# Norm scales and first tile in halves, last squares added by TensorE, and 24 unread products ahead of each norm's first product

**Trace summary.** One profiled execution on the slowest core, in us unless ns is written; L12 is line 12 of the kernel. 1 busy time (PEld: TensorE's weight loads), 2 busy tenths in 40 slices (PEclk: granted clock), 3 DMA queues, 4 the chain that ended last, 5 costly groups with the idle time before them and its releaser, 6 DMA issues.

```text
span 2719.4 us, 43278 instructions
## 1 busy us (share of the span) xinstructions
PE 2551.4 (94%) x18670; PEld 2388.0 (88%) x18670; DVE 1060.3 (39%) x1596; ACT 706.5 (26%) x1571; POOL 1211.2 (45%) x700
## 2 busy tenths in 40 slices
PE   8999999998898899999899999999998988999997
PEld 7978977997898799999898799679988977999997
DVE  6441222478543341221373321324786244212223
ACT  2053133135322430011122422321353134110111
POOL 4412520555465245565543034225554732555652
PEclk9999999999999899999999999999999998999998
DMA  5412410330243123333334123103202421233332
GB/s 172 134 33 87 109 42 17 79 89 22 81 134 94 34 69 87 87 92 86 86 96 127 40 80 94 42 24 86 74 24 95 141 78 32 78 88 92 86 86 64
DMA packets 354533, 214.59 MB, mean 79 GB/s; under 512 B 22316, under 2 KB 347240, under 8 KB 353704
## 3 DMA queue, kind: packets, MB, share of 16 engines
q1 hardware_dynamic: 320488, 179.73, 23.2%
q10 hardware_dynamic: 33856, 32.10, 3.8%
HBM read 196.09 MB, written 15.71 MB: 78 GB/s over the span
## 4 chain that ended last, share of the span: by engine, by line
PE 84%; DVE 9%; ACT 3%; issue 3%; POOL 0%; DMA 0%; ACTq 0%; SPq 0%; DVEq 0%; POOLq 0%
PE psum L719 20%; PE psum L717 20%; PE psum L718 20%; PE psum L788 2%; PE psum L827 2%; PE psum L729 2%; PE psum L1110 1%; PE psum L998 1%; DVE square_sum_and_rs L2020 1%; PE psum L747 1%; PE psum L921 1%; PE psum L748 1%; PE psum L749 1%; PE psum L762 1%; PE psum L764 1%
## 5 line engine op out<-in xcount | busy, mean ns | idle before, releaser
L650 POOL CAST w_hi<-w_raw 128x1024 fp32r<-128x1024 f32 x318 | 338.9, 1066 | 1344.7 <-PE psum L719 1165.9
L652 POOL TENSOR_TENSOR w_lo<-w_raw,w_hi 128x1024 fp32r<-128x1024 f32 x318 | 809.9, 2547 | 25.5
L717 PE MATMUL psum<-h_hi,w_hi 128*128 128x272 f32 x2720 | 794.2, 292 | 3.1 <-DVE U L1831 1.8
L719 PE MATMUL psum<-h_hi,w_lo 128*128 128x272 f32 x2720 | 792.4, 291 | 0.0
L718 PE MATMUL psum<-h_lo,w_hi 128*128 128x272 f32 x2720 | 787.8, 290 | 0.0
L717 PEld LDWEIGHTS psum<-h_hi,w_hi 128*128 128x128 f32 x2720 | 517.2, 190 | 6.5 <-DVE U L1831 2.0
L718 PEld LDWEIGHTS psum<-h_lo,w_hi 128*128 128x128 f32 x2720 | 517.8, 190 | 0.7 <-issue 0.5
L719 PEld LDWEIGHTS psum<-h_hi,w_lo 128*128 128x128 f32 x2720 | 516.5, 190 | 0.0
L717 PE MATMUL psum<-r_hi,w_hi 128*128 128x272 f32 x1696 | 492.1, 290 | 6.8 <-DVE hE L2114 3.3
L719 PE MATMUL psum<-r_hi,w_lo 128*128 128x272 f32 x1696 | 494.1, 291 | 0.0
L718 PE MATMUL psum<-r_lo,w_hi 128*128 128x272 f32 x1696 | 489.7, 289 | 0.0
(11 more groups left out here) (380 smaller groups left out, 3616.9 us busy)
## 6 DMA issues: line engine op xcount, KB each, us to landing
w_raw<-in_w_in SPq DMA_DIRECT2D x116, 512.0 KB, 3.8
w_raw<-in_w_up SPq DMA_DIRECT2D x64, 512.0 KB, 4.0
w_raw<-in_w_down SPq DMA_DIRECT2D x64, 512.0 KB, 4.0
w_raw<-in_w_branch SPq DMA_DIRECT2D x24, 512.0 KB, 3.4
w_raw<-in_w_out SPq DMA_DIRECT2D x16, 512.0 KB, 4.0
x_kept<-x SPq DMA_DIRECT2D x2, 2176.0 KB, 8.3
x<-x_kept SPq DMA_DIRECT2D x2, 2176.0 KB, 8.8
fKc<-in_cache_fox_k ACTq DMA_DIRECT2D x4, 1024.0 KB, 8.0
```

The source lines that it names most:

```text
L650: nc.gpsimd.tensor_copy(w_hi[:, at % SPLIT, :], raw[:, at % RAW, :]).then_inc(high_split, 1)
L652: nc.gpsimd.tensor_tensor(w_lo[:, at % SPLIT, :], raw[:, at % RAW, :], w_hi[:, at % SPLIT, :].bitcast(F32), ALU.subtract).then_inc(weights ...
L717: pe.matmul(dst, whi[:, k, :], hi[:, k, c0:c1], start=k == 0, stop=False)
L719: last = pe.matmul(dst, wlo[:, k, :], hi[:, k, c0:c1], start=False, stop=k == kt - 1)
```

**Old kernel.**

| what | value |
|---|---|
| time of three runs, median (lowest to highest) | 2720.0 us (2716.92 to 2720.11) |
| the profiled execution: its own time, its span | 2721.17 us, 2719.4 us |
| TensorE busy with matmuls | 2551.4 us, 94% of the span |
| VectorE, ScalarE, GpSimd busy | 1060.3 us, 706.5 us, 1211.2 us |
| mean granted TensorE clock | 0.966 of full speed |
| share of TensorE in the chain that ended last | 84% (VectorE 9%, ScalarE 3%) |

**Reference program.**

```python
def rmsnorm(x, g):
    y = x * rsqrt(mean(x * x, axis=-1) + EPS)
    return y * g

h = rmsnorm(x, g_norm[0])                      # norm 0
...                                            # three kinds of attention/recurrence, merged
x = x + rmsnorm(merged @ w_out, g_norm[1])     # norm 3
h = rmsnorm(x, g_norm[2])                      # norm 4
qx = h @ w_xq
...                                            # attention into 256 memory tokens
x = x + rmsnorm(ox @ w_xo, g_norm[3])          # norm 5
h = rmsnorm(x, g_norm[4])                      # norm 6
u = square(relu(h @ w_up)) @ w_down
x = x + rmsnorm(u, g_norm[5])                  # norm 7
```

**Modification.** There are four parts. `rs_of` takes Ln and Exp of each half in turn at norms 3, 5 and 7, and signals each. The first tile of `x` is handled in two halves in `post`, `x_low`, `x_parts` and `norm_products` (`UNITS`: nine units in place of eight tiles), its square still whole. At norms 3, 5 and 7 VectorE adds squares 0 to 6 alone, and TensorE adds the last tile's squares with two more products by ones. `norm_products` issues 24 matmuls of 272 columns, which nothing reads, between its waits for bank and weights and its wait for the first low part; it runs at norms 0, 4 and 6, so six times in all.

```diff
+WARM = 24
...
+        UNITS = [(0, slice(0, HALF)), (0, slice(HALF, NT))] + [(t, slice(0, NT)) for t in range(1, KT)]
+        NU = len(UNITS)
+        XG0, H0, MERGED, XG4, XG6 = 0, NU, NU + KT, NU + 2 * KT, 2 * NU + 2 * KT
+        H_PARTS = 3 * NU + 2 * KT
+
+        POSTS = (3, 5, 7)
+        RS_AT = [k + 1 + sum(j <= k for j in POSTS) for k in range(len(NORMS))]
...
-            for t in range(KT):
-                pe.wait_ge(h_lo_ready, since(h_lo_ready, base + t + 1))
+
+            for _ in range(WARM):
+                pe.matmul(banks[0][:, 1, 0:HALF], split[0][0][:, 0, :],
+                          split[0][0].rearrange("p k c -> p (k c)")[:, 0:HALF], start=True, stop=True)
+            for u, (t, tokens_of) in enumerate(UNITS):
+                pe.wait_ge(h_lo_ready, since(h_lo_ready, base + u + 1))
                 for name, G, (whi, wlo) in zip(names, banks, split):
                     for a in range(2):
                         c = slice(a * HALF, (a + 1) * HALF)
+                        if not tokens_of.start <= c.start < tokens_of.stop:
+                            continue
...
-                if t < KT // 2:
+                if u and t < KT // 2:
                     square_tile(pe, k, t)
...
             pe.wait_ge(square_sum_ready, since(square_sum_ready, k + 1 - sum(j < k for j in PE_SUMS)))
+            whole = k not in POSTS
             for a in range(2):
                 dst = bank_free(pe, ("stat", k, a))
-                pe.matmul(dst[:, 0:HALF], ones, acc[:, a * HALF:(a + 1) * HALF], start=True, stop=True) \
-                    .then_inc(fill_sem(("stat", k, a)), 1)
+                last = pe.matmul(dst[:, 0:HALF], ones, acc[:, a * HALF:(a + 1) * HALF], start=True, stop=whole)
+                if whole:
+                    last.then_inc(fill_sem(("stat", k, a)), 1)
+            if not whole:
+                pe.wait_ge(square_ready, since(square_ready, SQ0[k] + KT))
+                for a in range(2):
+                    pe.matmul(bank_of(("stat", k, a))[:, 0:HALF], ones, SQUARES[k][:, KT - 1, a * HALF:(a + 1) * HALF],
+                              start=False, stop=True).then_inc(fill_sem(("stat", k, a)), 1)
...
-                emptied(act, ("stat", k, 1)), emptied(act, ("stat", k, 0))
-                exp(rs, acc, scale=-0.5).then_inc(rs_ready, 1)
+                    if k in POSTS:
+                        emptied(act, name)
+                        exp(rs[:, a * HALF:(a + 1) * HALF], acc[:, a * HALF:(a + 1) * HALF], scale=-0.5) \
+                            .then_inc(rs_ready, 1)
+                if k not in POSTS:
+                    emptied(act, ("stat", k, 1)), emptied(act, ("stat", k, 0))
+                    exp(rs, acc, scale=-0.5).then_inc(rs_ready, 1)
...
-                v.wait_ge(rs_ready, since(rs_ready, k + 1))
-                for t in range(KT + 2):
-                    if t < KT:
+                for i in range(NU + 2):
+                    if i < NU:
+                        t, c = UNITS[i]
+                        if i < 2:
+                            v.wait_ge(rs_ready, since(rs_ready, RS_AT[k] - 1 + i))
                         n[0] += 1
-                        V.scalar_tensor_tensor(tmp[:, t, :], U[:, t, :], gT(gcol + t, gcol + t + 1), rs,
+                        V.scalar_tensor_tensor(tmp[:, t, c], U[:, t, c], gT(gcol + t, gcol + t + 1), rs[:, c],
                                                ALU.mult, ALU.mult).then_inc(vector_chain, 1)
-                    if 1 <= t <= KT:
-                        v.wait_ge(vector_chain, n[0] - 1 if t < KT else n[0])
-                        V.tensor_tensor(x[:, t - 1, :], x[:, t - 1, :], tmp[:, t - 1, :], ALU.add).then_inc(x_ready, 1)
-                    if t >= 2 and then:
-                        x_low(v, t - 2, *then)
+                    if 1 <= i <= NU:
+                        t, c = UNITS[i - 1]
+                        v.wait_ge(vector_chain, n[0] - 1 if i < NU else n[0])
+                        V.tensor_tensor(x[:, t, c], x[:, t, c], tmp[:, t, c], ALU.add).then_inc(x_ready, 1)
+                    if i >= 2 and then:
+                        x_low(v, i - 2, *then)
```

More of the change, by code:

```diff
@@ L480, in hybrid_encoder @@
         PE_SUMS = (0, 4, 6)
-        XG0, H0, MERGED, XG4, XG6, H_PARTS = 0, KT, 2 * KT, 3 * KT, 4 * KT, 5 * KT
+        UNITS = [(0, slice(0, HALF)), (0, slice(HALF, NT))] + [(t, slice(0, NT)) for t in range(1, KT)]
[4 more added lines that the diff above has]
+        RS_AT = [k + 1 + sum(j <= k for j in POSTS) for k in range(len(NORMS))]
         ident_loaded, consts_loaded = sem("ident_loaded"), sem("consts_loaded")
@@ L486, in hybrid_encoder @@
         PER_LAYER = [
-            (square_ready, sum(NORMS)), (square_sum_ready, len(NORMS) - len(PE_SUMS)), (rs_ready, len(NORMS)),
-            (h32_ready, KT), (h_hi_ready, H_PARTS), (h_lo_ready, H_PARTS), (x_ready, 3 * KT),
+            (square_ready, sum(NORMS)), (square_sum_ready, len(NORMS) - len(PE_SUMS)), (rs_ready, RS_AT[-1]),
+            (h32_ready, KT), (h_hi_ready, H_PARTS), (h_lo_ready, H_PARTS), (x_ready, 3 * NU),
             (cqn_ready, 1), (rope_ready, 3), (row_max, 68), (sample_probs, 4), (o_hi_ready, 19),
@@ L720, in gemm @@
             last.then_inc(fill_sem(name), 1)
-        SQUARES = {0: S["sqx"], 4: sq, 6: sq}
+        SQUARES = {0: S["sqx"], 3: sq, 4: sq, 5: S["sqx"], 6: sq, 7: S["sqx"]}
         def square_tile(pe, k, t):
@@ L1269, in x_parts @@
             def x_parts(act, k, base, gcol, hi):
-                for t in range(KT):
+                for u, (t, c) in enumerate(UNITS):
                     if base is not None:
-                        act.wait_ge(x_ready, since(x_ready, base + t + 1))
-                    nc.scalar.activation(hi[:, t, :], x[:, t, :], ACT.Copy, scale=gT(gcol + t, gcol + t + 1)) \
+                        act.wait_ge(x_ready, since(x_ready, base + u + 1))
+                    nc.scalar.activation(hi[:, t, c], x[:, t, c], ACT.Copy, scale=gT(gcol + t, gcol + t + 1)) \
                         .then_inc(h_hi_ready, 1)
+                    if u == 0:
+                        continue
                     nc.scalar.activation(SQUARES[k][:, t, :], x[:, t, :], ACT.Square).then_inc(square_ready, 1)
@@ L1653, in act_cross @@
                 rs_of(act, 5, D_MODEL)
-                x_parts(act, 6, KT, V_NORM + 4 * KT, h_hi)
+                x_parts(act, 6, NU, V_NORM + 4 * KT, h_hi)
                 rs_of(act, 6, D_MODEL)
@@ L1672, in layer @@
                 emptied(act, ("vec",), l=l - 1 if l else "in")
-                x_parts(act, 0, -KT if l else None, V_NORM, r_hi)
+                x_parts(act, 0, -NU if l else None, V_NORM, r_hi)
                 rs_of(act, 0, D_MODEL)
@@ L1700, in square_add @@
                 ins = V.tensor_tensor(acc, first, tiles[:, t, :], ALU.add)
-                if t < NORMS[k] - 1:
+                if t < NORMS[k] - 1 - (k in POSTS):
                     step(v, ins)
@@ L1706, in square_sum @@
             def square_sum(v, k, tiles):
-                for t in range(1, NORMS[k]):
+                for t in range(1, NORMS[k] - (k in POSTS)):
                     square_add(v, k, tiles, t)
@@ L1713, in low, with x_low @@
                     .then_inc(h_lo_ready, 1)
-            def x_low(v, t, base, gcol, hi, lo, l):
-                v.wait_ge(h_hi_ready, since(h_hi_ready, base + t + 1))
-                V.scalar_tensor_tensor(lo[:, t, :], x[:, t, :], gT(gcol + t, gcol + t + 1, l), hi[:, t, :].bitcast(F32),
+            def x_low(v, u, base, gcol, hi, lo, l):
+                t, c = UNITS[u]
+                v.wait_ge(h_hi_ready, since(h_hi_ready, base + u + 1))
+                V.scalar_tensor_tensor(lo[:, t, c], x[:, t, c], gT(gcol + t, gcol + t + 1, l), hi[:, t, c].bitcast(F32),
                                        ALU.mult, ALU.subtract).then_inc(h_lo_ready, 1)
             def post(v, k, gcol, tmp, *then):
-                v.wait_ge(rs_ready, since(rs_ready, k + 1))
-                for t in range(KT + 2):
-                    if t < KT:
+                for i in range(NU + 2):
[3 more added lines that the diff above has]
+                            v.wait_ge(rs_ready, since(rs_ready, RS_AT[k] - 1 + i))
                         n[0] += 1
-                        V.scalar_tensor_tensor(tmp[:, t, :], U[:, t, :], gT(gcol + t, gcol + t + 1), rs,
+                        V.scalar_tensor_tensor(tmp[:, t, c], U[:, t, c], gT(gcol + t, gcol + t + 1), rs[:, c],
                                                ALU.mult, ALU.mult).then_inc(vector_chain, 1)
-                    if 1 <= t <= KT:
-                        v.wait_ge(vector_chain, n[0] - 1 if t < KT else n[0])
-                        V.tensor_tensor(x[:, t - 1, :], x[:, t - 1, :], tmp[:, t - 1, :], ALU.add).then_inc(x_ready, 1)
-                    if t >= 2 and then:
-                        x_low(v, t - 2, *then)
+                    if 1 <= i <= NU:
[4 more added lines that the diff above has]
```

(12 more changed lines are left out.)

**Effect.** Run time stayed within half a per cent, down by 0.32%.

The changed kernel takes 2709.92 us (median of 9 runs, 2709.05 to 2717.83) beside 2720.11 us before (9 runs, 2715.86 to 2722.95). The ratio is 0.9968, with a 95% interval of 0.9959 to 0.9976: 6.5 to 11.2 us of 2720. The two profiled executions differ by 12.4 us of span (2719.4 and 2707.0 us); this pair lies a little wider apart than the medians.

What follows compares the result with a forecast made beforehand. The prediction took TensorE to bound the kernel, standing still at the output norms. Its terms, 4 + 4 + 6 + 1.7 - 3, gave about 12.7 us saved, so 2707.5 us, between 2700 and 2714.

Steps and rivals of the forecast that it cites:

- an earlier start and a higher clock would both reach the end of the products: Behind the first low part TensorE is the slower side, so both gains should reach the end; no separate size.
- Norm 5: 4 us, twice: At norm 5 of each layer, the shorter addition, the halves and the filler together save 4 us.
- keeps the clock up: about 2.2 us: At norm 5, about 3 us of filler fits inside the 5.53 us wait and holds the clock, saving about 2.2 us.
- the 1 us put down for scales and first tile in halves: At norm 5, halves shorten the 4.3 us from first scaling to first product; about 1 us is left.
- which the prediction put at 0.8: At norm 5 of each layer, doing without VectorE's last addition saves about 0.8 us.
- Norm 7 of layer 0: about 6 us: At norm 7 of layer 0, the longest sum wait, 4.6 us, so about 6 us saved.
- Norm 3 gives about nothing: At norm 3, the filler starts only after GpSimd's split of the second weights and runs into the first input; about nothing.
- The end of the kernel: about 1.7 us: At the end of the kernel, where there is no filler, about 1.7 us saved.
- The first norm 0 loses about 3 us: At the first norm 0, products wait for weights, not inputs, so 24 more matmuls cost about 3 us.
- The rival: Low clock makes the filler take over 5 us, delaying first products at norms 0, 3, 5; near 2727 us; slower: 0.04.

**Why the prediction was right on the sum, and where its steps failed.**

The forecast was 2707.5 us, by a sum of 12.7 us saved (4 us at norm 5 of each layer, 6 at norm 7 of layer 0, 1.7 at the end of the kernel, less 3 at the first norm 0); 2720.0 less 12.7 is 2707.3. The measured median is 2709.92 us, and the ratio gives 8.7 us. Direction and size hold, the size in part by luck: three terms of the sum do not hold, and they nearly cancel.

In what follows a join is the stretch from the start of the last product ahead of an output norm to the end of the last sums of squares behind it; there are five with products behind them (norms 3 and 5 of each layer, norm 7 of layer 0), and the end of the kernel is apart.

The main cause of the measured outcome is that the first product behind each of the five output norms comes earlier. In the traces the way from the last product ahead of the norm to the first one behind it fell from 51.0 to 37.5 us, summed over the five, while the stretch from there to the last squares stayed (107.2 and 107.6 us). The largest part that a run shows by itself is that TensorE adds the last squares: with that undone alone the kernel's ratio to before went from 0.9968 (0.9959 to 0.9976) to 0.9987 (0.9976 to 0.9998), 5.2 us with intervals that touch, and the five joins took 6.6 us more. The change without the unread matmuls still shortened the joins by 9.7 of 13.1 us. The unread matmuls (the filler) alone shortened them by 4.1 us and cost 2.8 us at the first norm 0, and left the time where it was (1.0003, 0.9994 to 1.0011).

The prediction also held that an earlier start and a higher clock would both reach the end of the products. The earlier start did. What the higher clock gave was used up: at full clock and with a whole first tile the stretch from the first product to the last squares took 19.65 us, from 20.9 to 22.4 us before, but with the first tile in halves it took 21.0 us at the same full clock. TensorE was the slower side there, as predicted, with whole tiles (it never stood still); with the halves it waited 0.7 us for the second one.

- **Norm 5: 4 us, twice.** Wrong. The joins there gave 1.15 and 0.95 us. The step that failed is that the filler "keeps the clock up: about 2.2 us". It ended 1.3 us ahead of the first product, TensorE stood still for another 0.7 us between the two halves of the first tile, and 13 matmuls started in 4 us at a clock of 0.57. With 36 unread matmuls in place of 24 the clock held, and the stretch behind the first product fell from 22.3 to 21.0 us at both norms 5. The other part of the miss is the 1 us put down for scales and first tile in halves, which have a price of 1.3 us behind the first product: with the first tile whole and 24 unread matmuls, in the one norm 5 where the clock held, the stretch took 19.65 us. There TensorE does not stand still, while with the halves it waits 0.7 us for the second one, and VectorE issues three more instructions. The scale itself came earlier, 2.75 us behind the start of the last product in place of 4.52; 1.1 us of this is the addition taken from VectorE (with it put back the way took 3.84 us), which the prediction put at 0.8. But the first scaling then met a GpSimd split (the part of its work that makes the low part of a weight) and took 1.48 us for half a tile, where it took 0.50 at norm 7.
- **Norm 7 of layer 0: about 6 us.** The size is right: 5.5 us. The 4.6 us wait for the sum was 2.8 us longer than at norm 5; 2.0 us of it was one addition on VectorE that was held by GpSimd's split, and took 2.75 us in place of 0.72. The Trainium skill, "SBUF — State Buffer", section "SBUF: two separate sides", says that VectorE and GpSimd share a port pair that is locked for a whole instruction, so that the one that starts second is fully blocked, and that a VectorE instruction with two SBUF inputs takes part in this against a GpSimd instruction that reads SBUF. The trace agrees: the addition has two inputs in SBUF, the split reads SBUF, and the addition started 0.54 us after the split and ended 0.59 us after its end. Another 1.0 us came from the clock: the four matmul instructions of the sum took 2.18 us at half clock before and 1.18 us after. That part is not sure: in the trace of the changed kernel with 36 unread matmuls, which come behind this point, they took 1.91 us.
- **Norm 3 gives about nothing, as the filler there starts only when GpSimd has split the second weights.** Wrong in result and reason: 1.8 and 3.7 us. The filler ran right behind the transposes of the memory keys and values, without a wait, and held the clock at 1.00 up to and behind the first product, which was at half clock before. There too the first scaling had met a split in the kernel before (it took 2.72 us in layer 1, 0.78 otherwise). With the products for the last squares standing in front, VectorE gets to its first scaling 0.9 us later, near the split's end, and loses almost nothing; with the squares back on VectorE the two halves took 2.33 us in place of 1.06, the clock fell, and each norm 3 lost 2.8 us.
- **The end of the kernel: about 1.7 us.** Wrong: 0.04 us in the traces. The way to the first scaling did fall from 5.10 to 4.46 us, but the way from there to TensorE's last instruction rose from 13.21 to 13.81 us, as the second half of the scale comes 0.8 us after the first and the transposes ahead of the stores need all tokens of `x`; with the first tile whole it took 13.19 us. VectorE's addition of 0.72 us was traded for products of 0.9 us on the same path.
- **The first norm 0 loses about 3 us.** Right: its last squares ended 2.8 us later. The products there waited for weights, not for inputs. With the unread matmuls left out at that place alone, the norm ended 3.1 us earlier than in the changed kernel, and the kernel took 2705.07 us (0.9946, 0.9933 to 0.9958).
- **The rival**, that the clock stays low for the filler itself, came true at the first norm 0 (24 matmuls in 5.32 us), and, with the filler alone, at norm 7 (5.24 us), where it delayed nothing: that join still took 2.3 us less. In the changed kernel the filler took 3.37 us at norm 7; with the last squares back on VectorE it took 5.08 us there.

In the traces the joins gave 13.1 us and the first norm 0 took 2.8 back, which leaves 10.3 us beside the 8.7 of the ratio. So the sum held because the 5.5 us of the two norms 3, which were not in it, stood in for most of the 7.6 us that the norms 5 (5.9 us short) and the end (1.7 us) did not give. Not settled is the share of the unread matmuls in the measured time: the stretches between the joins, which no edit touched, took between 2488.7 and 2504.5 us in the traces of the kernels of this case, as much as the effects under study. One of them, the attention into memory, came out at between 74.3 and 76.9 us, with 10.2 to 17.1 us of it at half clock.

**What to carry to other kernels.**

Where TensorE waits at a join, cut the join at the last product, at the first instruction that has the reduced value, and at the first product behind it, and see in each piece what ends it; a VectorE instruction that takes longer than usual beside a GpSimd one is a wait, though it counts as busy. Unread matmuls are worth their place only where the wait behind them is real and where they reach close to its end; where the operands are already there they are lost time. Delivering a first piece earlier helps only if the second follows as fast as it is consumed.

**What the runs showed of the hardware.**

- VectorE instructions with two inputs in SBUF that started during a GpSimd split ended 0.6 us after the split did for a whole tile, and 0.3 us for half a tile: 2.75 us for an addition (0.72 us otherwise), 2.72 us for a scaling (0.78 us otherwise), 1.48 us for a scaling of half a tile (0.50 us otherwise). VectorE's copies out of PSUM took 0.68 to 0.69 us whether a split ran beside them or not.
- With the first tile in halves, the granted clock fell to half where the filler ended 1.3 us before the first product and TensorE then stood still for another 0.7 us, and where it ended 1.9 us before it; it held where 0.6 to 0.8 us lay between them. With the first tile whole it held behind 2.0, 2.1 and 2.74 us, and fell behind 2.4, 2.6, 2.73 and 3.3 us. So the length of the gap alone did not decide it in these runs.
- 24 unread matmuls of 272 columns took 3.3 us at full clock and 5.3 us at half.
